# A hybrid decoder step on eight cores: small matmuls woven between the large ones, and turns, states and squares placed in separate quarters

**Profiler page.** The page is one execution under the profiler, slowest core; times in us unless marked ns, Lnnn a source line. Parts: engine busy times, 40 slices in busy tenths (PEclk is TensorE's granted clock), DMA queues, the critical chain, the costliest instruction groups (busy, mean ns, idle before and its releaser), DMA issues.

```text
span 1216.3 us, 15626 instructions; the slowest of 8 cores (1191.4 to 1216.3 us)
## 1 busy us (share of the span) xinstructions
PE 1061.5 (87%) x6234; PEld 809.0 (67%) x6234; DVE 905.3 (74%) x927; ACT 761.2 (63%) x730; POOL 108.1 (9%) x144
## 2 busy tenths in 40 slices
PE   5989999999999999999999996787877777676876
PEld 5978867887878887888888874454544444343443
DVE  5678445865769778869959877778877778777777
ACT  6685435645757556556557575676766666666565
POOL 1012001210012202202102020000000000000000
PEclk9998778899999999999999999899999999989999
DMA  9778565987889979868977989899999999999996
GB/s 282 254 242 270 178 207 180 295 267 246 263 262 310 302 233 309 292 252 271 300 262 263 317 274 311 271 339 337 334 338 339 339 333 328 348 330 342 323 338 207
DMA packets 52024, 349.25 MB, mean 287 GB/s; under 512 B 6114, under 2 KB 6515, under 8 KB 11504
## 3 DMA queue, kind: packets, MB, share of 16 engines
q1 hardware_dynamic: 48960, 338.24, 83.7%
q0 software_dynamic: 2992, 10.01, 2.4%
HBM read 341.61 MB, written 6.62 MB: 286 GB/s over the span
## 4 chain that ended last, share of the span: by engine, by line
PE 48%; DMA 22%; DVE 17%; ACT 8%; issue 4%; POOL 1%; DVEq 0%; ACTq 0%; SPq 0%
DMA raw<-weights 21%; DVE w_lo L1155 12%; PE acc L695 7%; PE acc L672 7%; ACT w_hi L910 7%; PE acc L696 7%; PE acc L673 7%; PE acc L674 7%; PE outs L649 4%; PE scored L649 4%; PE sums L649 2%; DMA work<-x_t 1%; DVE suffix L1185 1%; PE folded L649 0%; PE folded L707 0%
## 5 line engine op out<-in xcount | busy, mean ns | idle before, releaser
L1155 DVE TENSOR_TENSOR w_lo<-raw,w_hi 128x2048 fp32r<-128x2048 f32 x316 | 726.8, 2305 | 208.9 <-ACT w_hi L910 206.1
L910 ACT ACTIVATE w_hi<-raw 128x2048 fp32r<-128x2048 f32 x316 | 602.6, 1911 | 193.9 <-DMA raw<-weights 150.8
L672 PE MATMUL acc<-a_parts,w_hi 128*128 128x264 f32 x880 | 258.9, 294 | 3.9 <-DVE w_lo L1155 3.9
L673 PE MATMUL acc<-a_parts,w_hi 128*128 128x264 f32 x880 | 255.1, 290 | 0.0
L674 PE MATMUL acc<-a_parts,w_lo 128*128 128x264 f32 x880 | 254.8, 289 | 0.0
L695 PE MATMUL acc<-w_hi,own_h 128*80 128x512 f32 x416 | 174.9, 421 | 10.0 <-DVE w_lo L1155 5.3
L672 PEld LDWEIGHTS acc<-a_parts,w_hi 128*128 128x128 f32 x880 | 172.8, 196 | 11.7 <-DVE w_lo L1155 7.4
L673 PEld LDWEIGHTS acc<-a_parts,w_hi 128*128 128x128 f32 x880 | 172.8, 196 | 0.8
L695 PE MATMUL acc<-w_hi,own_a 128*80 128x512 f32 x320 | 131.0, 409 | 48.4 <-DVE w_lo L1155 45.4
L674 PEld LDWEIGHTS acc<-a_parts,w_lo 128*128 128x128 f32 x880 | 172.0, 195 | 0.0
L696 PE MATMUL acc<-w_lo,own_h 128*80 128x512 f32 x416 | 170.3, 409 | 0.0
(11 more groups left out here) (225 smaller groups left out, 985.9 us busy)
## 6 DMA issues: line engine op xcount, KB each, us to landing
raw<-weights SPq DMA_DIRECT2D x316, 1024.0 KB, 7.6
raw<-weights SPq DMA_DIRECT2D x12, 256.0 KB, 5.9
work<-x_t SPq DMA_DIRECT2D x4, 528.0 KB, 9.5
st<-state_gla POOLq DMA_DIRECT2D x4, 512.0 KB, 8.7
gla_prompt<-ps POOLq DMA_DIRECT2D x8, 256.0 KB, 3.2
gla_sample<-st POOLq DMA_DIRECT2D x4, 512.0 KB, 4.4
st<-state_hgrn POOLq DMA_DIRECT2D x4, 256.0 KB, 6.1
hgrn_prompt<-ps POOLq DMA_DIRECT2D x4, 256.0 KB, 5.2
```

The costliest lines, as they stand in the source:

```text
L672: pe.matmul(sums, hi[:, cols], a_hi[:, kt, :], start=kt == 0, stop=False)
L673: pe.matmul(sums, hi[:, cols], a_lo[:, kt, :], start=False, stop=False)
L910: act.activation(w_hi[:, i % PART_N, :], raw_of(i), ACT.Copy).then_inc(hi_made, 1)
L1155: dve.tensor_tensor(w_lo[:, i % PART_N, :], raw_of(i), w_hi[:, i % PART_N, :].bitcast(F32), ALU.subtract).then_inc(lo_made, 1)
```

**Old kernel.**

| | before |
|---|---|
| time, median of 2 | 1216.83 us (1216.68 to 1216.98) |
| the profiled execution's own time | 1218.13 us |
| its span, slowest core | 1216.3 us (cores 1191.4 to 1216.3) |
| TensorE busy | 1061.5 us (87%) |
| TensorE's weight loads | 809.0 us (67%) |
| VectorE busy | 905.3 us (74%) |
| ScalarE busy | 761.2 us (63%) |
| GpSimd busy | 108.1 us (9%) |
| mean DMA rate | 287 GB/s, 349.25 MB |

**Computes.**

```python
def _layer(x, s_gla, s_hg, lb, ...):
    h = _rmsnorm(x, norm_mix)
    proj = h @ w_in
    q_a, k_a, v_a, gr_a, r_a, q_b, f_b, i_b, r_b, m_a, m_b = jnp.split(proj, idx, axis=-1)
    ...
    o_a, s_a = _chunked_gated_linear_attention(qa, ka, va, log_ga, s_gla)
    o_a = _rmsnorm(o_a, gla_norm).reshape(B, L, GLA_HEADS * GLA_DV).astype(x.dtype) * jax.nn.silu(r_a)
    ...
    o_b, s_b = _chunked_gated_linear_attention(qb, kb, ib, log_f, s_hg)
    o_b = _rmsnorm(o_b, hg_norm).reshape(B, L, HG_HEADS * HG_DV).astype(x.dtype) * jax.nn.silu(r_b)
    merged = jax.nn.sigmoid(m_a) * (o_a @ w_branch_a) + jax.nn.sigmoid(m_b) * (o_b @ w_branch_b)
    x = x + merged @ w_out
    hid = jnp.square(jax.nn.relu(_rmsnorm(x, norm_mlp) @ w_up))
    x = x + hid @ w_down
    return x, s_a.astype(x.dtype), s_b.astype(x.dtype)

# one step of the attention
o_inter = jnp.einsum('bhtk,bhkv->bhtv', qc * jnp.exp(a), s)
scores = jnp.einsum('bhtk,bhsk,bhtsk->bhts', qc, kc, decay)
o = o_inter + jnp.einsum('bhts,bhsv->bhtv', scores, vc)
s_new = s * jnp.exp(a_last[:, :, 0, :, None]) + jnp.einsum('bhsk,bhsv->bhkv', kc * jnp.exp(a_last - a), vc)
```

**Change tried.** Three things change. First, TensorE's small work of quarter i is now a generator that yields after each small matmul; if quarter i + 1 is an own quarter of the first phase, it is stepped once in each of the 7 places between that quarter's 8 large matmuls, and what is left runs behind them. Otherwise it runs behind quarter i as before. Second, `place` puts the users of bank W (turns of keys, states, squares), and likewise the turns of values, in quarters at least GAP = 2 apart (with an exception next to all-token quarters), and the turns of the last batch's keys, and so its states, start at the quarter `WB, 0, 2`, where the first phase ends. The order of the last eight `WB` quarters in the stream changes with it. Third, the decay factor that the sample state needs is copied by GpSimd to a buffer with two slots, so that the totals of the next batch need not wait for the last state of the batch before, and the evacuation of keys waits for the turn of its own tile only.

```diff
--- before.py
+++ after.py
@@ -67,6 +67,10 @@
          ("decay", (10,)))
 KEYS_AT = 10
 
+GAP = 2
+
+LAST_TURN = "WB", 0, 2
+
 IN_PIECES = 3
 
 
@@ -105,8 +109,7 @@
         out += late
 
 
-    out += [("WB", c, 2) for c in range(ACC_N)] + [("WB", c, 3) for c in range(ACC_N)]
-    out += [("WB", ACC_N, 2), ("WB", ACC_N, 3)]
+    out += [("WB", c, q) for c in range(NC) for q in (2, 3)]
     for kind, blocks in (("WO", NC), ("UP", FF // CW)):
         out += [(kind, c, q) for q in range(3) for c in range(ACC_N)]
         for c in range(ACC_N):
@@ -190,12 +193,23 @@
     def turned_at(self, b):
         return self.levels_at(b) + 6 + heads_of(b)
 
+    def apart(self, quarter, used):
+
+        def whole(n):
+            return n < self.n and self.order_of[n][0] in "KV"
+
+        while any(abs(n - quarter) < GAP and not (n == quarter - 1 and whole(quarter))
+                  and not (n == quarter + 1 and whole(n)) for n in used):
+            quarter += 1
+        used.append(quarter)
+        return quarter
+
     def place(self):
 
         for name, quarters in GATES:
             for half, quarter in enumerate(quarters):
                 self.at(quarter, name, half)
-        turned, head_made = KEYS_AT + 1, 0
+        turned, head_made, sums_used, turns_used = KEYS_AT + 2, 0, [], []
         for kind, n in self.items:
             quarters = self.quarters_of(kind, n)
             e = quarters[-1]
@@ -210,26 +224,28 @@
                     self.at(first + step, "levels", n, step)
                 for u in range(heads_of(n)):
                     self.at(first + 5 + u, "scores", n, u)
+                at = self.at_quarter[LAST_TURN] if n == BATCHES - 1 else self.turned_at(n)
                 for j in range(4):
-                    self.at(self.turned_at(n) + j, "turn_k", n, j)
+                    self.at(self.apart(at, sums_used), "turn_k", n, j)
+                k_turned = sums_used[-1]
             elif kind == "V":
                 scores = self.levels_at(batch_of(n)) + 5 + heads_of(batch_of(n))
                 for j in range(4):
                     self.at(quarters[j], "values", n, j)
-                    turn = max(quarters[j] + 4, turned)
+                    turn = self.apart(max(quarters[j] + 4, turned), turns_used)
                     self.at(turn, "turn_v", n, j)
 
                     done = max(turn + 1, scores, head_made if j == 3 else 0)
                     self.at(done, "out", n, j)
-                turned = max(done, self.turned_at(batch_of(n)) + 3)
-                for j in range(2 if n < HA else 1):
-                    self.at(turned, "state", n, j)
-                    turned += 1
                 if n < HA:
                     self.at(done + 1, "adds", n)
-                for stage, late in zip(("squares", "guess", "head", "head_hi", "head_lo"), (2, 3, 3, 5, 6)):
-                    self.at(done + late, stage, n)
-                head_made = done + 6
+                squared = done + 2 if n == 0 else self.apart(done + 2, sums_used)
+                for stage, late in zip(("squares", "guess", "head", "head_hi", "head_lo"), (0, 1, 1, 3, 4)):
+                    self.at(squared + late, stage, n)
+                head_made = squared + 4
+                for j in range(2 if n < HA else 1):
+                    turned = self.apart(max(done, k_turned + GAP), sums_used) + 1
+                    self.at(turned - 1, "state", n, j)
             else:
                 if kind == "WB":
                     self.at(quarters[1], "z", "PB", n)
@@ -366,6 +382,7 @@
         q_raw, qver = q_all[:, 0, :, :], q_all[:, 1:, :, :]
         x_squares[2] = q_all[:, :, :, :].rearrange("p a b c -> p (a b c)")[:, 0:4 * T].rearrange("p (a b) -> p a b", b=T)
         tots = sb("tots", [P, 4, OWN])
+        sample_decay = sb("sample_decay", [P, 2, 4])
         sc_lv = sb("sc_lv", [OWN, SC_N, OWN])
         sc_pre = sb("sc_pre", [P, 4, 2, OWN_P])
         sc_own = sb("sc_own", [OWN, 4, OWN])
@@ -584,9 +601,6 @@
             def totals(b):
 
                 src = own_g(b)
-                if b > 0:
-
-                    was_read(pool, "W", last_state(last_unit(b - 1)))
                 for at, n in ((0, 20), (20, 10), (30, 5), (35, 2), (37, 1)):
                     pairs = src[:, :, 0:2 * n].rearrange("p j (n h) -> p j n h", h=2)
                     dst = tots[:, :, at:at + n]
@@ -601,6 +615,10 @@
                 was_filled(pool, "S", ("scores", b, heads_of(b) - 1))
                 for j in range(4):
                     pool.tensor_scalar(k[:, j, 0:PRE], k[:, j, 0:PRE], tots[:, j, 37:38], 1.0, ALU.mult, ALU.mult)
+                if b > 1:
+
+                    was_read(pool, "W", last_state(last_unit(b - 2)))
+                pool.tensor_copy(sample_decay[:, b % 2, :], tots[:, :, 34])
                 pool.tensor_copy(k[:, :, PRE:NPR], kver[:, LEVELS - 1, :, 0:OWN_P])
                 pool.tensor_copy(k[:, :, NPR:T], kver[:, 2, :, OWN_P:OWN]).then_inc(khat_made, 1)
 
@@ -652,7 +670,8 @@
                 if ST.fill[bank, key] > 1:
                     pe.wait_ge(free[bank], ST.fill[bank, key] - 1)
 
-            def quarter(i):
+            def quarter(i, between):
+
                 kind, n, q = ST.order_of[i]
                 no, use = ST.bank[(kind, n, q) if kind in "KV" else group(kind, n, q)]
                 first = q == 0 or (kind == "WB" and q == 2)
@@ -693,8 +712,13 @@
                         if i >= WHOLE:
                             pe.wait_ge(last_lo, 4 * (i - WHOLE) + m + 1)
                         pe.matmul(sums, x[:, kt, :], hi[:, cols], start=first and m == 0, stop=False)
+                        next(between, None)
                         ins = pe.matmul(sums, x[:, kt, :], lo[:, cols], start=False, stop=last and m == 3)
+                        if m < 3:
+                            next(between, None)
                 ins.then_inc(mm_done, 1)
+                for _ in between:
+                    pass
 
             def fold(kind, n):
                 no = ST.fold[kind, n]
...
             def scores(b, u):
 
@@ -728,22 +755,29 @@
 
                 for j in tiles:
                     small(S[0:OWN, 0:2 * OWN], kv(0)[:, j, :], q_all[:, 0:2, j, :], j == tiles[0], j == tiles[-1])
+                    yield
                 for lv in range(1, LEVELS):
                     for j in tiles:
                         small(S[0:OWN, (lv + 1) * OWN:(lv + 2) * OWN], kv(lv)[:, j, :], qver[:, lv, j, :],
                               j == tiles[0], j == tiles[-1])
+                        yield
                 at = SC_N * OWN
                 for c, rows in enumerate((P, PRE - P)):
                     for j in tiles:
                         ins = small(S[0:rows, at + c * OWN_P:at + (c + 1) * OWN_P], k[:, j, c * P:c * P + rows],
                                     qver[:, LEVELS, j, 0:OWN_P], j == tiles[0], j == tiles[-1])
-                ins.then_inc(full["S"], 1)
+                        if (c, j) == (1, tiles[-1]):
+                            ins.then_inc(full["S"], 1)
+                        yield
 
             def turn(src, name, bank, key):
                 empty(name, key)
                 pe.transpose(bank[:, 0:P], src[:, 0:P], eye[:])
+                yield
                 pe.transpose(bank[:, P:2 * P], src[:, P:2 * P], eye[:])
+                yield
                 pe.transpose(bank[0:OWN, 2 * P:3 * P], src[:, PRE:T], eye[:]).then_inc(full[name], 1)
+                yield
 
             def out(u, v):
 
@@ -757,14 +791,18 @@
                 h = u % 2 if u < HA else v
                 o = U[:, v * OWN:(v + 1) * OWN]
                 small(o, v_tok[0:OWN, 2, cols], sc_own[:, h, :], True, False)
+                yield
                 small(o[:, 0:OWN_P], v_tok[:, 0, cols], sc_pre[:, h, 0, :], False, False)
+                yield
                 small(o[:, 0:OWN_P], v_tok[0:PRE - P, 1, cols], sc_pre[0:PRE - P, h, 1, :], False, False)
+                yield
                 for j in range(2 if u < HA else 1):
                     tile = 2 * h + j if u < HA else v
                     ins = small(o[:, OWN_P:OWN], st[:, u % 2, j, cols], qver[:, 3, tile, OWN_P:OWN], False,
                                 u >= HA or j == 1)
-                if v == 3:
-                    ins.then_inc(full["U"], 1)
+                    if v == 3 and (u >= HA or j == 1):
+                        ins.then_inc(full["U"], 1)
+                    yield
 
...
 
 
             def x_sums():
@@ -857,34 +904,44 @@
                 pe.wait_ge(own_row_made, 1)
                 small(F[0:2 * OWN, 0:1], guess_t[0:1, 0:2 * OWN], ones[0:1, 0:1]).then_inc(own_turned, 1)
 
-            for i in range(ST.n + 3):
-                if 0 < i < ST.n:
-                    quarter(i)
+            def small_work(i):
+
                 for stage in ST.stages.get(i, ()):
                     name, n = stage[0], stage[1]
                     if name == "gate":
                         if n == 0:
                             own_row()
```

(61 more changed lines are left out.)

**Estimate beforehand.** TensorE was taken as the bound up to 742 us, the weight stream after; 1216.8 + 22 - 5 - 4 = 1230 us, taken as 1226 because waits may hide part of the switches; 8 times in 10 between 1198 and 1245.

**Effect.** Change in run time: +0.99%.

The changed kernel takes 1224.76 us (median of 24 runs, 1222.3 upward) against 1216.68 us (median of 23 runs). The ratio is 1.0099, with a 95% interval from 1.0072 to 1.0125: 1% slower. In a few runs of most kernels cores of one die fall to a lower clock and the time grows by 25 to 90 us; the ratios leave these runs out, the medians count them.

A forecast was written before the change was run, and what follows sets the result against it.

The forecast's parts named there:

- cost of the weave: Own quarters before 742 us: small float32 matmuls woven one by one between large ones add 22 us.
- gain of the placement: First 742 us: 5 us from shorter TensorE waits and 4 us from moving the last batch's turns and states.
- waits that might hide part of the cost: TensorE's waits may hide part of the switches, so 1226 us was taken instead of the sum of 1230 us.
- Step 1: Own quarters before 742 us: 235 woven float32 matmuls each pay a 0.14 us switch, 22 us after deductions.
- The two gaps: Around a row of scores: first starts after 0.33 us instead of 0.23, own matmul behind takes 0.27 instead of 0.23.
- The share of 0.6: Estimated share of some 390 float32 matmuls before 742 us that are woven, giving 235.
- Step 2: Own quarters: a transposition after an own matmul starts with no gap, so weaving one is free.
- Step 3: Before 742 us: separate placement shortens TensorE's longest wait, 5 us; last batch's turns and states move to slack, 4 us.
- The rival: Gap comes from semaphore waits ahead of groups; weaving saves some 0.1 us for each of 235: 1184 us; over 2% faster: 0.13.

**Why the prediction was right in its time and wrong in two of its terms.**

The forecast was 1226 us; the kernel took 1224.76 us. It was the sum of a cost of the weave (+22 us) and a gain of the placement (-9 us), less 4 us for waits that might hide part of the cost. Both signs held and both sizes were too small, the cost by 12.5 us and the gain by 14 to 19, and the errors cancelled. That the time came out within 2 us is luck: on cores 0 to 5 the change lost 24 us (1195.5 to 1220.0), where the sum has 9.

**Main cause.** The weave costs 34.5 us: with the new placement alone the kernel took 1190.27 us, with the weave on it 1224.76 us. The placement gives 28 us back on the slowest core, from 1218.75 us in the same session (23 us by the ratio of 0.981). On cores 0 to 5 the weave costs 35 us. With only the narrow float32 matmuls kept in rows these cores took 1203.1 us, with all float32 matmuls in rows 1194.3 us, with no weave 1184.8 us: so the narrow ones bring 17 us, the wide ones 9 and the rest of the weave 9.5. A narrow one has weights of 40 columns or rows (8 rows in some); those that are dear in themselves are the scores with 40 columns, 0.36 us set alone between large float32r matmuls instead of 0.10 in a row. Woven alone, the narrow ones make the kernel slower than the whole weave (1226.2 us against 1220.0 us on cores 0 to 5).

**Step 1: each woven float32 matmul pays a switch of 0.14 us, 235 of them, 22 us in all. Wrong in kind and too small.** The two gaps that I read at the edges of a row of scores were real, but the scores begin with a matmul on 40 columns, and I took the gap for one of the data type. The wide ones show none: a woven state matmul of 128 x 128 costs 0.22 us against 0.23 in a row, a wide step of an output 0.20 against 0.23. The scores with 40 columns pay 0.20 to 0.26 each. An output's first step, with 40 rows, pays 0.10, which the three wide steps behind it give back (1.02 to 1.07 us for the four woven, 1.03 in a row). And only 175 float32 matmuls are woven, not 235: a count from the schedule, with seven places in a quarter and 14 steps in many a score. The share of 0.6 was an estimate, the true one is 0.45. In time the step said 22 us where the runs say 34.5.

**The rest of the cost.** The switch explains less than half of it: 58 scores with 40 columns are woven, and at 0.20 to 0.26 us that makes 14 us. Three more things belong to it.

First, waits. In the own quarters between the all-token quarters TensorE waits 14.1 us after the change and 4.7 with the placement alone (core 2). The prediction took 4 us off because waits might hide part of the switches; they grew by 9.4 us instead. One source is cover that is lost. With the placement alone a plain own quarter of 1.9 us stands between the scores and the outputs that need them; in the weave the scores that found no place run behind it, directly ahead of the next small work, and TensorE waits 1.35 us ahead of the first outputs, which it did not before. For the copy of the scores it waits 2.3 us in five places instead of 1.6 in two (60 to 760 us). Others are waits for split weights, as the 0.78 us in a quarter that has no small work.

Second, the clock. Between 120 and 145 us both kernels have a stretch at a granted clock of 0.50, the lower of the two levels, 1.2 GHz. With the placement alone it lasts from 124.0 to 130.8 us on core 2 and TensorE was busy without a wait before it, with the weave from 126.9 to 140.5 us, behind the wait of 1.35 us; an output takes 2.38 us in it instead of 1.33. Why it lasts twice as long was not tried. The placement alone, core 2:

```profile
120.00:130.00 10.00, 10.00 (x57) 9.72 (x58) 2.86 (x2) 2.98 (x4) 2.84 (x5) 0.70 0.86 281
130.00:140.00 10.00, 8.88 (x58) 7.22 (x56) 4.28 (x6) 4.66 (x6) 0.00 (x0) 0.96 0.29 105
```

From 60 to 200 us the mean clock of cores 0 to 5 is 0.91 to 0.93 after the change and 0.95 to 0.98 with the placement alone, which on 140 us makes some 6 us, an estimate that overlaps with the waits. The stretch of own quarters around that low clock, 22.7 us instead of 14.1, is a third of the 25.6 us that the weave adds between the all-token quarters.

Third, some 7 us are lost behind the last all-token quarter: from there to the end cores 0 to 5 take 521 us instead of 514 in the profiled executions. What loses them was not followed.

**Step 2: a woven transposition is free. Right as read, though not shown for the whole.** A fold costs 0.07 us either way and a turn 0.11 or less. With 204 transpositions woven and the float32 matmuls of a stage in one piece the kernel took 1201.03 us, 11 us above the placement alone (9.5 on cores 0 to 5). Of these some 6 lie before the end of the last all-token quarter and 2 behind it; the stretches between all-token quarters are 3 us longer on core 2, 1.2 of that waits. No run separates the transpositions from the lumps in the middle of a quarter, so the rest is open.

**Step 3: separate placement is worth 5 us and the late states 4. The first near its size, the second mis-sized.** On cores 0 to 5 the placement gives 10.7 us (1195.5 to 1184.8). Without the late states and the new order of the last quarters it gives 2 us, so these two give 8. The distance did win some 6 us up to the last all-token quarter, but 3 were lost behind it. I looked only at the longest wait in the table and not at what a wait does behind the last all-token quarter: there the weight stream stopped with it (DMA share 0.76 and clock 0.66 in the kernel before from 731 to 751 us, 1.00 and 1.00 without the wait), and the weights set the pace of all that follows (DMA share 0.99 from 811 to 1151 us).

The remaining 12 to 18 us on the slowest core come with the clock of cores 6 and 7. In the kernel before core 6 is granted 0.78, 0.76 and 0.82 in three stretches in which core 3 has 0.91, 0.99 and 1.00:

```profile
core 6: us, PE busy (x) PEld busy (x) DVE busy (x) ACT busy (x) POOL busy (x), PEclk, DMA share, GB/s
80.00:130.00 50.00, 49.57 (x313) 42.52 (x312) 38.34 (x56) 24.80 (x26) 13.88 (x15) 0.78 0.79 253
130.00:180.00 50.00, 46.99 (x244) 37.48 (x244) 24.23 (x26) 23.01 (x32) 2.28 (x5) 0.76 0.56 179
180.00:260.00 80.00, 80.00 (x485) 64.64 (x485) 53.09 (x71) 44.78 (x42) 11.68 (x14) 0.82 0.76 249
```

Core 6 with the placement alone, in the same three:

```profile
80.00:130.00 50.00, 46.19 (x314) 40.56 (x315) 38.62 (x57) 25.90 (x28) 14.03 (x16) 0.89 0.87 253
130.00:180.00 50.00, 48.83 (x303) 38.98 (x303) 34.01 (x35) 31.36 (x36) 2.24 (x4) 0.98 0.76 232
180.00:260.00 80.00, 80.00 (x562) 66.16 (x561) 55.11 (x73) 46.49 (x56) 10.36 (x20) 1.00 0.83 267
```

Nothing in the prediction stood for this. It is no property of the placement as such: on another chip a kernel with placement at a distance had cores 6 and 7 at 0.943. So I leave open why these two cores are held, and count these us neither for the change nor against it. With the clock alike on all cores, the change is a loss of 24 us and not of 8.

**The other side.** The rival said that the gap comes from semaphores ahead of a group, and that a lone matmul would have its weights loaded under its neighbour, which gave 1184 us. It falls for the scores with 40 columns: inside a score no matmul but the first waits for anything, and each starts 0.39 us behind its neighbour all the same. For the wide ones it holds in part, 0.01 to 0.04 us each.

**What a page says.** The Trainium skill, "TensorEngine Tiling (Array Packing)", Key Properties, states that changing the tiling mode, not just the tile, drains TensorE. The same page, under Available Configurations, lists modes of 64 and 32 rows or columns beside 128. That fits which of the float32 matmuls here pay: those with 40 columns or 40 rows do (0.36 us against 0.10, 0.44 against 0.34), those with 96 or 128 do not. One form here does not fit: the transposition of 128 x 40 costs 0.11 us woven and in a row. So no run here shows that the mode is the cause; a run with the narrow weights padded to 80 columns would test it, and was not made.

**What to carry to other kernels.**

Before small matmuls are woven between large ones, read their cost by form, start to start, in a row and alone: here those with weights of 96 to 128 rows and columns cost the same as in a row or a little less, and those with 40 columns two to three and a half times as much, so these belong together. Count the waits too: the weave was meant to fill TensorE, and it waited 9.4 us longer. A change in two parts can hide a gain of 2% behind a loss of 3%: measure the parts alone. And look for the gain of a placement where the stream behind the bound engine stops, not in the longest wait alone.

**What the runs showed of the hardware.**

A lone float32 matmul of 40 columns between float32r matmuls of 80 columns cost 0.36 us, four of them in a row 0.40 us together. Its first instruction started 0.39 us behind the large matmul (0.23 when a large one or a transposition follows in a row), the large one behind it 0.20 us later.

A float32 matmul with weights of 128 x 128, also two instructions, cost 0.22 us alone and 0.23 in a row: mixing float32 and float32r in itself cost nothing measurable.

The same kernel on the same chip ran cores 6 and 7 at a mean clock of 0.949 and the other six at 0.973 in most of its runs, and another kernel with the same matmuls in another order ran all eight at 0.978 to 0.980. In the kernel before, cores 6 and 7 stood at 0.81 from 200 to 240 us while cores 4 and 5 of the same die had 1.00.
